# The output projection by token tiles, in one block with the second norm, the router, the token search and the experts

### Which function is being tuned?

```python
m = sigmoid(g_a) * (ya @ w_branch_a) + sigmoid(g_b) * (yb @ w_branch_b)
x = x + m @ w_out                                            # output projection
x = x + expert_choice_ffn(rmsnorm(x, norm2_g), w_router, w_exp_gate, w_exp_up, w_exp_down)
return rmsnorm(x, final_g)

def expert_choice_ffn(x, w_r, w_g, w_u, w_d):                # once for prompt, once for sample
    C = 2 * T / 16                                           # 32 tokens of the prompt, 128 of the sample
    aff = softmax(x @ w_r)                                   # T x 16
    gate, idx = top_k(aff.T, C)
    xe = x[idx]
    h = silu(xe @ w_g[e]) * (xe @ w_u[e])
    ye = (h @ w_d[e]) * gate
    return zeros.at[idx].add(ye)
```

### Which lines change?

The stages `wo`, `rt` and `ex` become one block, `mx`. The output projection goes by token tiles: `m` is the stationary operand and 512 columns of `w_out` move past it, so that the result has tokens on rows and is not turned. The rows of `m` and `w_out` are loaded in 16 alternating pieces of 512 KB through five buffers, and the first three token tiles (of the sample) are built up side by side, row block by row block, as the pieces come. The two prompt tiles are fourth and fifth, then come the other five tiles of the sample. Norm, turn and router of a tile run while the next tile is multiplied, with the router's operands exchanged. Softmax and token search are split by group: those of the prompt run while later sample tiles are multiplied. The weights of the first expert are loaded after the last tile's product; the lo parts of the first six weight tiles move from VectorE to GpSimd, and the two gathers of an expert each wait for their own copy of the index column.

```diff
-def residual(nc, C, x_prompt, x_sample, w_out, m_dram, x2):
...
-def route(nc, C, norm2_g, w_router, x2, x3, h2, aff_p, aff_s):
...
-def experts(nc, C, aff_p, aff_s, h2, x3, w_g, w_u, w_d):
+def mixer(nc, C, x_prompt, x_sample, w_out, norm2_g, w_router, m_dram, x3, h2, w_g, w_u, w_d):
...
+    PIECES, XR, OUTER = 5, 3, 3
+    ORDER = list(range(NT_PROMPT, NT_PROMPT + OUTER)) + list(range(NT_PROMPT)) + list(range(NT_PROMPT + OUTER, NT))
+    PROMPT_DONE = OUTER + NT_PROMPT
+    WIDTHS = NT - NT_PROMPT, NT_PROMPT
...
+            m_hi, m_lo = sb("m_hi", [P, KC, T_SAMPLE], F32R), sb("m_lo", [P, KC, T_SAMPLE], F32R)
+            mp_hi, mp_lo = sb("mp_hi", [P, KC, T_PROMPT], F32R), sb("mp_lo", [P, KC, T_PROMPT], F32R)
+            o_hi, o_lo = sb("o_hi", [P, KC, D], F32R), sb("o_lo", [P, KC, D], F32R)
+            piece_raw = sb("piece_raw", [P, PIECES, D])
+            mp_raw = piece_raw[:, 1:3, :].rearrange("p a (k t) -> p (a k) t", t=T_PROMPT)
+            x2 = [sb(f"x2_{i}", [P, D]) for i in range(XR)]
+            h = [sb(f"h{i}", [P, D]) for i in range(2)]
+            hT, gain = sb("hT", [P, KC, P]), sb("gain", [P, D])
...
+        def acc(i):
+            return (big[0][:], big[1][:], turned[:, 0:D])[i if i < OUTER else (i + 1) % 2]
+        def piece_of(n):
+            k = n // 2
+            return (m_hi, m_lo, k) if n % 2 else (o_hi, o_lo, k)
+        def sp_pieces(sp):
+            for n in range(2 * KC):
+                if n >= PIECES:
+                    sp.wait_ge(s["piece_hi"], n - PIECES + 1)
+                    sp.wait_ge(s["piece_lo"], n - PIECES + 1)
+                k = n // 2
+                src = m_dram[k * P:(k + 1) * P, T_PROMPT:T] if n % 2 else w_out[k * P:(k + 1) * P, :]
+                sp.dma_start(piece_raw[:, n % PIECES, :], src).then_inc(piece_loaded[n % PIECES], 16)
+                if n == PIECES:
+                    sp.dma_start(gain[:], norm2_g.broadcast_to([P, D])).then_inc(s["gain_loaded"], 16)
+                    sp.dma_start(wr[:], w_router.rearrange("(k p) e -> p k e", p=P)).then_inc(s["wr_loaded"], 16)
+                    for i in range(XR):
+                        sp_x(sp, i)
+            sp.wait_ge(s["piece_hi"], 2 * KC - 2)
+            sp.wait_ge(s["piece_lo"], 2 * KC - 2)
+            sp.dma_start(mp_raw, m_dram.rearrange("(k p) t -> p k t", p=P)[:, :, 0:T_PROMPT]).then_inc(s["mp_loaded"], 16)
...
+        def act_square(act, i):
+            act.wait_ge(s["x2_ready"], i + 1)
+            if i >= 2:
+                act.wait_ge(s["row_turned"], i - 1)
+                act.wait_ge(row_stored[i % 2], 16 * (i // 2))
+            nc.scalar.activation(h[i % 2][:], x2[i % XR][:], ACT.Square, accum_out=ssq[:, i:i + 1]).then_inc(s["ssq_ready"], 1)
+        def act_root(act, i):
+            act.wait_ge(s["var_ready"], i + 1)
+            nc.scalar.activation(std[:, i:i + 1], var[:, i:i + 1], ACT.Sqrt).then_inc(s["std_ready"], 1)
+        def act_rowT(act, i):
+            act.wait_ge(s["row_turned"], i + 1)
+            if i:
+                act.wait_ge(s["routed"], i)
+            nc.scalar.activation(hT[:].rearrange("p k t -> p (k t)"), turned[:, 0:D], ACT.Copy).then_inc(s["rowT_ready"], 1)
+        def dve_evict(dve, i):
+            dve.wait_ge(x2_loaded[i % XR], 16 * (i // XR + 1))
+            dve.wait_ge(s["acc_done"], i + 1)
+            nc.vector.tensor_tensor(x2[i % XR][:], acc(i), x2[i % XR][:], ALU.add).then_inc(s["x2_ready"], 1)
+        def dve_scale(dve, i):
+            c = slice(i, i + 1)
+            dve.wait_ge(s["ssq_ready"], i + 1)
+            nc.vector.tensor_scalar(var[:, c], ssq[:, c], 1.0 / D, EPS, ALU.mult, ALU.add).then_inc(s["var_ready"], 1)
+            dve.wait_ge(s["std_ready"], i + 1)
+            nc.vector.reciprocal(rstd[:, c], std[:, c]).then_inc(s["rstd_ready"], 1)
+            dve.wait_ge(s["rstd_ready"], i + 1)
+            nc.vector.scalar_tensor_tensor(out=h[i % 2][:], in0=x2[i % XR][:], scalar=rstd[:, c], in1=gain[:],
+                                           op0=ALU.mult, op1=ALU.mult).then_inc(s["row_ready"], 1)
+        def pe_out(i, k):
+            t = ORDER[i]
+            hi, lo, n = (mp_hi, mp_lo, t) if t < NT_PROMPT else (m_hi, m_lo, t - NT_PROMPT)
+            c = slice(n * P, (n + 1) * P)
+            for a, b, first, last in ((hi, o_hi, True, False), (hi, o_lo, False, False), (lo, o_hi, False, True)):
+                for half in range(2):
+                    w = slice(half * 512, (half + 1) * 512)
+                    mm = nc.tensor.matmul(acc(i)[:, w], a[:, k, c], b[:, k, w], start=(first and k == 0),
+                                          stop=(last and k == KC - 1))
+            if k == KC - 1:
+                mm.then_inc(s["acc_done"], 1)
+        def pe_turn_row(pe, i):
+            pe.wait_ge(s["row_ready"], i + 1)
+            if i:
+                pe.wait_ge(s["rowT_ready"], i)
+            else:
+                pe.wait_ge(s["x2_ready"], OUTER)
+            for k in range(KC):
+                mm = nc.tensor.transpose(turned[:, k * P:(k + 1) * P], h[i % 2][:, k * P:(k + 1) * P], C.ident[:])
+            mm.then_inc(s["row_turned"], 1)
+        def pe_route(pe, i):
+            pe.wait_ge(s["rowT_ready"], i + 1)
+            if not i:
+                pe.wait_ge(s["wr_loaded"], 16)
+            z, n = (1, ORDER[i]) if ORDER[i] < NT_PROMPT else (0, ORDER[i] - NT_PROMPT)
+            for k in range(KC):
+                mm = nc.tensor.matmul(logits[z][:, n * NE:(n + 1) * NE], hT[:, k, :], wr[:, k, :], start=(k == 0), stop=(k == KC - 1))
+            mm.then_inc(s["routed"], 1)
...
+        def dve_shift(dve, z):
+            (shifted, _, _), (top, _, _) = soft[z], soft_row[z]
+            table = logits[z].rearrange("p (t e) -> p t e", e=NE)
+            dve.wait_ge(s["routed"], (NT, PROMPT_DONE)[z])
+            nc.vector.tensor_reduce(top[:], table, AX.X, ALU.max).then_inc(s["top_ready"], 1)
+            dve.wait_ge(s["top_ready"], 2 - z)
+            nc.vector.tensor_tensor(shifted[:], table, wide(top, z), ALU.subtract).then_inc(s["shifted_ready"], 1)
...
-        def split_lo(dve, kind, e, k):
+        def split_lo(eng, ops, kind, e, k):
             i, r = slot(kind, e, k, RAW), slot(kind, e, k, RING)
-            dve.wait_ge(s["w_hi_ready"], KC * phase(kind, e) + k + 1)
-            nc.vector.tensor_tensor(w_lo[r][:], raw[i][:], w_hi[r][:].bitcast(F32), ALU.subtract).then_inc(s["w_lo_ready"], 1)
+            eng.wait_ge(s["w_hi_ready"], KC * phase(kind, e) + k + 1)
+            ops.tensor_tensor(w_lo[r][:], raw[i][:], w_hi[r][:].bitcast(F32), ALU.subtract).then_inc(s["w_lo_ready"], 1)
...
+        def pool_gather_s(pool, e):
+            nc.gpsimd.tensor_copy(cur_s[:], col_s[:, bass.ds(e, 1)]).then_inc(s["cur_ready"], 1)
+            pool.wait_ge(s["cur_ready"], 2 * e + 1)
             st.stand(pool)
             nc.gpsimd.indirect_dma_start(x_s[:], None, h2[1], bass.IndirectOffsetOnAxis(ap=cur_s[:], axis=0)).then_inc(s["gathered_s"], 16)
+        def pool_gather_p(pool, e):
+            nc.gpsimd.tensor_copy(cur_p[:], col_p[:, bass.ds(e, 1)]).then_inc(s["cur_ready"], 1)
+            pool.wait_ge(s["cur_ready"], 2 * e + 2)
+            st.stand(pool)
             nc.gpsimd.indirect_dma_start(x_p[:], None, h2_p, bass.IndirectOffsetOnAxis(ap=cur_p[:], axis=0)).then_inc(s["gathered_p"], 16)
...
+                sp_pieces(sp)
+                for i in range(NT):
+                    sp_rows(sp, i)
+                sp.wait_ge(s["acc_done"], NT)
                 sp_phase(sp, GATE, 0, first=True)
                 sp_phase(sp, UP, 0, first=True)
+                sp.wait_ge(s["routed"], NT)
+                sp.wait_ge(s["x3_stored"], 16 * NT)
+                for i in range(2):
+                    sp.wait_ge(row_stored[i], 16 * NT // 2)
...
+                    act_piece(act, n)
+                act.wait_ge(s["mp_loaded"], 16)
+                nc.scalar.activation(mp_hi[:], mp_raw, ACT.Copy).then_inc(s["mp_hi_ready"], 1)
+                for i in range(NT):
+                    if i >= OUTER:
+                        act_rowT(act, i - 1)
+                    act_square(act, i)
+                    act_root(act, i)
+                    if i == PROMPT_DONE:
+                        act_exp(act, 1)
+                    if 1 <= i < OUTER:
+                        act_rowT(act, i - 1)
+                act_rowT(act, NT - 1)
+                act_exp(act, 0)
+                act.wait_ge(s["acc_done"], NT)
+                act.wait_ge(s["routed"], NT)
+                for i in range(2):
+                    act.wait_ge(row_stored[i], 16 * NT // 2)
...
+                for n in range(RING):
+                    split_lo(pool, nc.gpsimd, *LEAD[n])
                 pool.wait_ge(s["columns_ready"], 4)
-                pool_gather(pool, 0)
+                for i in range(2):
+                    pool.wait_ge(row_stored[i], 16 * NT // 2)
+                pool_gather_s(pool, 0)
+                pool_gather_p(pool, 0)
...
```

(202 more changed lines are left out.)

135 lines of the change are left out of this document (3 added, 132 removed).

### What does the profiler show before the change?

The page is one execution under the profiler, slowest core; times in us unless marked ns, Lnnn a source line. Parts: engine busy times, 40 slices in busy tenths (PEclk is TensorE's granted clock), DMA queues, the critical chain, the costliest instruction groups (busy, mean ns, idle before and its releaser), DMA issues. The chain is left out here.

```text
span 2764.6 us, 45614 instructions
## 1 busy us (share of the span) xinstructions
PE 2504.0 (91%) x17742; PEld 2275.6 (82%) x17742; DVE 1325.7 (48%) x1593; ACT 951.1 (34%) x1265; POOL 656.1 (24%) x492
## 2 busy tenths in 40 slices
PE   5999899999999999999966997984599999999993
PEld 4999899999999999999966996982477777777772
DVE  4133310025656557557553111216777777777772
ACT  4222311112222221321312111223366666666663
POOL 1231221124335235235233111210111102111101
PEclk7999999999999999999988998997799999999996
DMA  3112322110101101101004232307378888888875
GB/s 114 31 37 76 116 79 74 42 56 24 33 16 46 32 15 44 35 15 40 25 0 152 69 102 110 124 27 291 128 270 310 289 314 285 318 282 319 279 257 179
DMA packets 189640, 349.54 MB, mean 126 GB/s; under 512 B 15120, under 2 KB 117520, under 8 KB 189584
## 3 DMA queue, kind: packets, MB, share of 16 engines
q1 hardware_dynamic: 181904, 327.80, 33.2%
q0 software_dynamic: 7680, 20.98, 3.1%
HBM read 301.54 MB, written 47.19 MB: 126 GB/s over the span
## 5 line engine op out<-in xcount | busy, mean ns | idle before, releaser
L1583 DVE TENSOR_TENSOR ex_w_lo<-ex_raw,ex_w_hi 128x1024 fp32r<-128x1024 f32 x384 | 463.1, 1222 | 201.1 <-ACT ex_w_hi L1577 186.4
L1577 ACT ACTIVATE ex_w_hi<-ex_raw 128x1024 fp32r<-128x1024 f32 x384 | 407.3, 1061 | 199.3 <-PE ex_big L1735 188.4
L174 PE MATMUL hg_proj<-trunk_h_hi,hg_w_hi 128*128 128x320 f32 x768 | 244.6, 319 | 0.0
L175 PE MATMUL hg_proj<-trunk_h_lo,hg_w_hi 128*128 128x320 f32 x768 | 237.4, 309 | 0.0
L176 PE MATMUL hg_proj<-trunk_h_hi,hg_w_lo 128*128 128x320 f32 x768 | 237.4, 309 | 0.0
L1733 PE MATMUL ex_big<-ex_w_hi,ex_xT_hi 128*128 128x512 f32 x512 | 205.8, 402 | 5.5 <-DVE ex_xT_lo L1607 5.5
L1734 PE MATMUL ex_big<-ex_w_hi,ex_xT_lo 128*128 128x512 f32 x512 | 200.9, 392 | 0.0
L1735 PE MATMUL ex_big<-ex_w_lo,ex_xT_hi 128*128 128x512 f32 x512 | 200.6, 392 | 0.0
L174 PE MATMUL hg_proj<-trunk_h_hi,trunk_w_hi 128*128 128x320 f32 x512 | 161.5, 316 | 5.3 <-POOLq L199 5.3
L175 PE MATMUL hg_proj<-trunk_h_lo,trunk_w_hi 128*128 128x320 f32 x512 | 159.2, 311 | 0.0
L176 PE MATMUL hg_proj<-trunk_h_hi,trunk_w_lo 128*128 128x320 f32 x512 | 159.1, 311 | 0.0
(11 more groups left out here) (330 smaller groups left out, 6384.2 us busy)
## 6 DMA issues: line engine op xcount, KB each, us to landing
ex_raw<-in_w_exp_gate_dram SPq DMA_DIRECT2D x128, 512.0 KB, 8.8
ex_raw<-in_w_exp_up_dram SPq DMA_DIRECT2D x128, 512.0 KB, 6.9
ex_raw<-in_w_exp_down_dram SPq DMA_DIRECT2D x128, 512.0 KB, 10.4
trunk_w_raw<-in_w_in_dram SPq DMA_DIRECT2D x48, 512.0 KB, 4.2
hg_w_raw<-in_w_in_dram SPq DMA_DIRECT2D x16, 512.0 KB, 3.9
ya<-gm_ya SPq DMA_DIRECT2D x8, 640.0 KB, 3.5
m_a<-ma_m SPq DMA_DIRECT2D x8, 640.0 KB, 3.5
yb<-hg_Kt_b SPq DMA_DIRECT2D x8, 640.0 KB, 5.0
```

The lines of the kernel that those rows point to most:

```text
L174: nc.tensor.matmul(out, self.hi[s][:, k, :], x_hi[:, k, c], start=(k == 0), stop=False)
L175: nc.tensor.matmul(out, self.hi[s][:, k, :], x_lo[:, k, c], start=False, stop=False)
L1577: nc.scalar.activation(w_hi[r][:], raw[i][:], ACT.Copy).then_inc(s["w_hi_ready"], 1)
L1583: nc.vector.tensor_tensor(w_lo[r][:], raw[i][:], w_hi[r][:].bitcast(F32), ALU.subtract).then_inc(s["w_lo_ready"], 1)
```

### How fast was the old version?

| | before |
|---|---|
| median of three runs | 2761.42 us |
| the profiled execution's own time | 2766.4 us |
| its span in the profile | 2764.6 us |
| mean granted clock of TensorE | 0.952 |
| TensorE (PE) busy | 2504.0 us, 91% |
| VectorE (DVE) busy | 1325.7 us, 48% |
| ScalarE (ACT) busy | 951.1 us, 34% |
| GpSimd (POOL) busy | 656.1 us, 24% |
| DMA | 349.54 MB, 126 GB/s over the span |

### What was expected?

The prediction took four successive stretches, each with its own limit, as bounding the changed part: loading, projection, norm and router, search. 12 - 6 + 35 + 6 = 47, plus one for list work, about 48 us saved: 2713 us, between 2698 and 2732.

### What happened to the run time?

Faster: a run takes 1.8% less time than it did.

| | before | after |
|---|---|---|
| median of four runs | 2762.27 us | 2713.48 us |
| span of the profiled execution | 2764.6 us | 2710.0 us |
| mean granted clock of TensorE | 0.952 | 0.965 |

The ratio is 0.9824, 95% interval 0.9807 to 0.9842: 48.8 us less at the medians.

A forecast was written before the change was run, and what follows sets the result against it.

The forecast's parts named there:

- this term: Norm and router after the projection: of 49 us only the last tile's chain stays, 35 us saved.
- the last tile's chain: Between projection and search: add, square, scale, turn, router and softmax of the last tile stay uncovered, an estimated 14 us.
- the new stretch: Projection with turns and router products of nine tiles between its products: about 134 us, 6 more than before.
- an earlier first product: Loading before the projection: the first product needs two pieces instead of all rows, saving about 12 us.
- a longer projection: Projection on TensorE: with nine tiles' turns and router products and a cold start, 6 us more than before.
- the wait for all rows: Loading in the kernel before: the first product was taken to need all rows; two pieces instead save about 12 us.
- the border of its window: Loading before the change: counted as a 19 us stretch from 1713 us, with TensorE busy 4.6 us.
- a cold start: Start of the new projection stretch on TensorE: adds an estimated 3 us.
- The prompt's search under the products: Token search: the prompt's part, 5.9 us, goes under the products, the sample's stays bare; 6 us in the sum.
- the shorter list work: List work: shorter after the change, one us more saved.
- The risk that GpSimd's lo parts hold VectorE up in the search: Search: GpSimd now writes lo tiles during it; if that holds VectorE up, up to 15 us come back.
- The strongest way to a slower kernel: Projection: waits between tiles keep TensorE's clock at 0.50, the 134 us double, about 2845 us; chance of slower 0.03.

### Why was the prediction right?

The main cause is that the row work (norm, turn and router) of nine of the ten tiles no longer stands alone behind the projection, but between and under the products of the next tile. Between the projection's last add and the first wave of the sample's token search the kernel before spent 50.3 us and the changed one 14.9: 35.4 of the 51.5 us that the two profiles differ by from the last add of the stage before to the end. The forecast gave this term 35 us, with 14 for the last tile's chain. (It spoke of four engines that wait for each other there; the profile shows three at work, and GpSimd with none.)

Not all of the 35.4 us is waiting that is now covered. Turn and router run on TensorE itself, 2.5 us a tile, and some 22 us of them are now paid inside the projection. The projection is still only 0.5 us longer, because about as much left it, by the trace: the turns of its result, an estimated 8 us, most of a slow start of an estimated 11 us, and an estimated 4 us by wider products. The forecast allowed for the 22 us in the 134 us that it gave the new stretch. No run measures these parts one by one. The exchange of the router's operands did not make the router shorter: it takes 1.85 us a tile, and took 3.63 us for two.

With turn and router of six of the ten tiles put in front of the next tile's product, the kernel took 2774.07 us, 60.6 more than the changed kernel and 12 more than before the change (ratio 1.004, 1.0026 to 1.0055): in that order the whole gain is lost. This shows that the order matters, and not that the overlap saved 60 us, since TensorE there waits for each tile by itself, while the kernel before passed two tiles every 5.8 us. The vanished block boundary was not measured apart. Before, the first turn came 9.5 us after the last add, 4.7 of them VectorE's wait for the gain and the router's weights; now the last row's turn comes 4.4 us after it, so an estimated 5 of the 35.4 us are the boundary's.

The forecast's split of the start was off, its sum was not. It gave 12 us for an earlier first product, which before the change was said to need all rows, and took 6 back for a longer projection. Measured are 7.4 and 0.5, net 6.9 against 6. The step that failed is the wait for all rows: before the change the first product stood at 1724.5 us, when the first row block was split, and the first 24 products then crept to 1739.1 us, block by block, at the pace of the lo parts (the remainders of the split tiles), which GpSimd and VectorE wrote in about 4.0 us each. The forecast counted this creep up to 1732 us, the border of its window, as loading. The border is the end of one term and the start of the other, so that the error cancels in the sum. The length it gave for the new stretch, 134 us, was measured as 134.8, and its two estimates hold: 2.4 us for turn and router of a tile, measured 2.5, and 3 us for a cold start, measured 2.8. That a later start is paid nearly in full is shown: with the first product held back by 26.3 us, until all sixteen pieces were there, the kernel took 2736.49 us, 23.0 more.

The prompt's search under the products was put at 6 us and the shorter list work at one; from the sample's first wave to the last index column 6.7 us less were measured. With that search placed behind the last row, the chain in front of the sample's search grew by 7.2 us in the trace; the kernel took 2718.16 us, 4.7 more at the medians, with intervals that overlap.

The risk that GpSimd's lo parts hold VectorE up in the search, up to 15 us, did not come: the search is as long with them as without them, 35.75 us. Instead the way from the index columns to the experts' first product got 2.1 us shorter, which the forecast did not have. With the lo parts put back on VectorE 1.75 of them were lost in the trace: GpSimd's first index copy took 1.11 us beside VectorE's lo parts and 0.18 without them. The time of that one run, 2714.92 us, lies among those of the changed kernel.

The strongest way to a slower kernel was a granted clock that stays at 0.50 because of waits between tiles. Its mechanism is real and its condition did not hold: in the changed kernel TensorE has no idle time from 1768 to 1849 us and the granted clock there is 1.00, at 2.4 GHz. With turn and router put in front of each product, TensorE idled 5.7 us per tile, and 4.7 of the 10.4 us lost per tile were work that took longer at 1.2 GHz. But the granted clock of that stretch was 0.79 and not 0.50: in each tile the pairs of products started 0.85 us or more apart at first and 0.46 us apart after it rose again, so that six such waits cost 60.6 us and not the 134 us of the forecast's rival. The Trainium skill's page "TensorE: Matmul & The Clock Gate", section "HAM oscillation — how this bites in real kernels", tells of a kernel whose clock falls anew in every tile's wait; this run agrees with it: in each of the six tiles the router took 3.59 us instead of 1.85.

### What carries over to other kernels?

Put the small work of one tile between the large products of the next, and place it so late in them that its inputs are there: turn and router in front of the products cost 10.4 us per tile, while the turn behind six of eight product groups and the router behind the last cost no idle time, only their own 2.5 us of TensorE. Price a gap on TensorE at more than its length, since the work behind it can run at the lower clock; here a gap of 5.7 us cost 10.4. When a forecast takes a term from the border of a time window, look at the instruction that really starts there, and at what it waited for.

### What did the runs show of the hardware?

VectorE's search and GpSimd's subtractions do not disturb each other: 35.75 us of MAX8, FIND_INDEX8 and MATCH_REPLACE8 with and without 13.9 us of GpSimd beside them. VectorE's subtractions of two tiles in SBUF do disturb GpSimd: its copy of one column takes 1.11 and 1.25 us beside them and 0.18 alone. Before the change both engines subtracted at once while the rows were loaded, and three of 1280 columns took 11.9 us on VectorE, 4.0 each, where one of 1024 columns alone takes 1.2:

```profile
1711.51 1.23 DVE L1398 TENSOR_TENSOR mx_o_lo<-mx_piece_raw,mx_o_hi 128x1024 fp32r<-128x1024 f32 x1 [8.01 <-ACT mx_o_hi L1393]
```

The Trainium skill's page "SBUF — State Buffer", section "SBUF: two separate sides", says that a VectorE instruction with two SBUF inputs and a GpSimd instruction that reads SBUF exclude each other for a whole instruction. The traces agree: the subtractions have two such inputs of full length, while the search's instructions take one of 512 columns, for FIND_INDEX8 and MATCH_REPLACE8 with the eight values brought by an instruction of their own (MATCH_VALUE_LOAD, 0.08 us), and last 0.66 to 0.68 us each, with GpSimd or without.
